# Writing out the engine loops, dropping jobs for a layer that does not exist, and moving two table switches

**Profiler page.** One profiled execution on the slowest core, in us unless ns is written; L12 is line 12 of the kernel. 1 busy time (PEld: TensorE's weight loads), 2 busy tenths in 40 slices (PEclk: granted clock), 3 DMA queues, 4 the chain that ended last, 5 costly groups with the idle time before them and its releaser, 6 DMA issues.

```text
span 1706.8 us, 26956 instructions
## 1 busy us (share of the span) xinstructions
PE 1607.5 (94%) x9434; PEld 1462.8 (86%) x9434; DVE 899.6 (53%) x1597; ACT 765.5 (45%) x1176; POOL 17.8 (1%) x39
## 2 busy tenths in 40 slices
PE   6799999998988899999989999999898889999996
PEld 2399989996966699989979998999696669998996
DVE  5655544336685655544336554533667565554433
ACT  2355544325535555543255544432552555554332
POOL 0000000000000000000000000000000000000000
PEclk9999999999999999999999999999999999999998
DMA  6833685345501433474343368534550144337331
GB/s 232 333 107 125 249 294 182 130 159 182 181 1 38 173 123 123 137 282 138 129 167 100 124 247 293 191 124 165 181 181 1 36 163 130 124 126 298 132 124 65
DMA packets 70613, 268.20 MB, mean 157 GB/s; under 512 B 9387, under 2 KB 10444, under 8 KB 69900
## 3 DMA queue, kind: packets, MB, share of 16 engines
q1 hardware_dynamic: 67164, 248.96, 41.7%
q0 software_dynamic: 3376, 18.35, 2.8%
HBM read 260.73 MB, written 6.55 MB: 157 GB/s over the span
## 4 chain that ended last, share of the span: by engine, by line
PE 87%; DVE 6%; issue 3%; DMA 2%; ACT 2%; POOL 0%; DVEq 0%; SPq 0%; ACTq 0%; POOLq 0%
PE bank L529 26%; PE bank L531 25%; PE bank L530 25%; PE bank L538 4%; PE bank L867 1%; PE bank L829 1%; DVE y L1271 1%; DMA w_m<-w_mod 1%; DVE rstd L1266 1%; PE bank L753 1%; PE bank L617 1%; DMA f_cst<-tneg 1%; DVE sb_s L1457 1%; ACT prob_t L1068 1%; PE bank L856 1%
## 5 line engine op out<-in xcount | busy, mean ns | idle before, releaser
L1207 DVE TENSOR_TENSOR w_lo<-w_raw,w_hi 128x1024 fp32r<-128x1024 f32 (+2 forms) x288 | 373.6, 1297 | 527.5 <-ACT w_hi L927 526.6
L529 PE MATMUL bank<-h_hi,w_hi 128*128 128x386 f32 (+1 forms) x1760 | 606.3, 344 | 1.3 <-DVE w_lo L1207 0.8
L531 PE MATMUL bank<-h_hi,w_lo 128*128 128x386 f32 (+1 forms) x1760 | 596.1, 339 | 0.0
L530 PE MATMUL bank<-h_lo,w_hi 128*128 128x386 f32 (+1 forms) x1760 | 595.5, 338 | 0.0
L927 ACT ACTIVATE w_hi<-w_raw 128x1024 fp32r<-128x1024 f32 (+2 forms) x288 | 322.1, 1118 | 528.2 <-PE bank L531 527.6
L529 PEld LDWEIGHTS bank<-h_hi,w_hi 128*128 128x128 f32 x1760 | 332.0, 189 | 20.9 <-issue 14.0
L530 PEld LDWEIGHTS bank<-h_lo,w_hi 128*128 128x128 f32 x1760 | 332.8, 189 | 1.2
L531 PEld LDWEIGHTS bank<-h_hi,w_lo 128*128 128x128 f32 x1760 | 332.3, 189 | 0.0
L530 PE MATMUL bank<-hid_lo,w_hi 128*128 128x384 f32 x704 | 238.4, 339 | 0.0
L529 PE MATMUL bank<-hid_hi,w_hi 128*128 128x384 f32 x704 | 238.4, 339 | 0.0
L531 PE MATMUL bank<-hid_hi,w_lo 128*128 128x384 f32 x704 | 238.4, 339 | 0.0
(11 more groups left out here) (194 smaller groups left out, 1123.5 us busy)
## 6 DMA issues: line engine op xcount, KB each, us to landing
w_raw<-w_gu SPq DMA_DIRECT2D x176, 512.0 KB, 3.3
w_m<-w_mod SPq DMA_DIRECT2D x160, 512.0 KB, 6.3
w_raw<-w_dn SPq DMA_DIRECT2D x64, 704.0 KB, 4.0
w_raw<-w_in SPq DMA_DIRECT2D x26, 512.0 KB, 3.4
w_raw<-w_out SPq DMA_DIRECT2D x16, 512.0 KB, 3.4
cst<-consts POOLq DMA_DIRECT2D x8, 688.0 KB, 5.9
spec<-f_spec POOLq DMA_DIRECT2D x2, 2304.0 KB, 8.2
spc<-spec POOLq DMA_DIRECT2D x8, 576.0 KB, 5.1
```

Of the source, the lines that this page charges most:

```text
L529: mm(out, w_hi[:, wn, c], rhs_hi, start=first, stop=False)
L530: mm(out, w_hi[:, wn, c], rhs_lo, start=False, stop=False)
L531: return mm(out, w_lo[s][:, c], rhs_hi, start=False, stop=last)
L1207: TT(w_lo[unit % RAW][:, 0:n], w_raw[unit % RAW][:, 0:n], w_hi[:, unit % HIS, 0:n], ALU.subtract).then_inc(unit_lo.sem, 1)
```

**Timings so far.**

- time, median of 3 runs: 1708.38 us (1708.3 to 1711.51)
- span of the profiled execution: 1706.8 us
- TensorE matmul busy: 1607.5 us (94%)
- VectorE busy: 899.6 us (53%)
- ScalarE busy: 765.5 us (45%)
- chain that ended last: TensorE 87%, VectorE 6%, issue 3%, DMA 2%, ScalarE 2%
- instruction queues q8 and q14: 0.57 MB and 0.31 MB
- granted TensorE clock, mean: 0.985

**Computes.**

```python
def rmsnorm(x, g):
    xf = x.astype(F32)
    y = xf * lax.rsqrt(jnp.mean(xf * xf, axis=-1, keepdims=True) + RMS_EPS)
    return (y * g.astype(F32)).astype(x.dtype)

def modulation(cvec, w, b):          # once for each layer, w is 1024 x 9216
    m = jax.nn.silu(cvec) @ w + b
    return m.reshape(m.shape[0], 1, N_SUB, 3, D_MODEL)

def swiglu(h, wg, wu, wd):           # 1024 -> 2816 -> 1024
    return (jax.nn.silu(h @ wg) * (h @ wu)) @ wd

def trunk_layer(x, m, latent, ...):
    h = rmsnorm(x, g[0]) * (1 + m[:, :, 0, 1]) + m[:, :, 0, 0]
    x = x + 0.5 * m[:, :, 0, 2] * rmsnorm(swiglu(h, wg[0], wu[0], wd[0]), g[1])
    h = rmsnorm(x, g[2]) * (1 + m[:, :, 1, 1]) + m[:, :, 1, 0]
    p = h @ w_in
...
    y = jnp.concatenate([y_f, y_h, y_a], axis=-1) @ w_out
    x = x + m[:, :, 1, 2] * rmsnorm(y, g[3])
    h = rmsnorm(x, g[4]) * (1 + m[:, :, 2, 1]) + m[:, :, 2, 0]
    x = x + 0.5 * m[:, :, 2, 2] * rmsnorm(swiglu(h, wg[1], wu[1], wd[1]), g[5])
    return x, k, v
```

**Patch.** The hardware loops (`Fori`) of all engines become loops of the program that writes the instructions, so each pass is written out and its counts are constants. In the last layer's second feed-forward block the two modulation jobs are no longer made: their loads, matmuls, transposes, copies and final additions go, and so do the coefficients of a third layer. And ScalarE gets a square root of one column ahead of the down projection and of the output projection; its result is overwritten by the real one.

```diff
             def ffn(layer, n):
                 first = ROUNDS - 1 - JOBS[n]
+                ahead = n == 0 or layer + 1 < DEPTH
...
-                with sp.Fori(1, first) as i:
+                for i in range(1, first):
                     gate_up(i)
-                gate_up(first, own=True)
-                with sp.Fori(first + 1, ROUNDS - 1) as i:
-                    gate_up(i, before=True, own=True)
-                gate_up(ROUNDS - 1, before=True)
+                gate_up(first, own=ahead)
+                for i in range(first + 1, ROUNDS - 1):
+                    gate_up(i, before=ahead, own=ahead)
+                gate_up(ROUNDS - 1, before=ahead)
...
-                with pe.Fori(first, ROUNDS - 1) as i:
-                    body(i, True)
+                for i in range(first, ROUNDS - 1):
+                    body(i, n == 0 or layer + 1 < DEPTH)
...
-            with act.Fori(0, DEPTH) as layer:
+            for layer in range(0, DEPTH):
                 pre_norm(layer, 0)
...
-                with act.Fori(0, ROUNDS - 1) as i:
+                for i in range(0, ROUNDS - 1):
                     tile_steps(i, 0)
                     tile_steps(i, 1)
 
                 tile_steps(ROUNDS - 1, 0)
                 tile_steps(ROUNDS - 1, 1)
                 act.wait_ge(coef_ready.sem, coef_ready.at(layer, 4 * n + 1))
+                A(sd[:, 0:1], epsc[:, :], ACT.Sqrt)
                 for t in range(KT):
...
             def project_out(layer):
                 act.wait_ge(coef_ready.sem, coef_ready.at(layer, 3))
                 act.wait_ge(kv_stored.sem, kv_stored.at(layer, 16))
+                A(sd[:, 0:1], epsc[:, :], ACT.Sqrt)
                 for t in range(OUTT):
...
-                with dve.Fori(first, ROUNDS - 1) as i:
-                    tile_steps(i, 0, True)
-                    tile_steps(i, 1, True)
+                ahead = n == 0 or layer + 1 < DEPTH
+                for i in range(first, ROUNDS - 1):
+                    tile_steps(i, 0, ahead or i == first)
+                    tile_steps(i, 1, ahead)
                 last = JOB_FFN[n] + JOBS[n] - 1
-                job_finish(layer * JL + (last + 3), layer * NMOD + (last + 2))
+                if ahead:
+                    job_finish(layer * JL + (last + 3), layer * NMOD + (last + 2))
...
                 if n == 0:
                     coefs(layer, 1)
-                else:
+                elif ahead:
                     coefs(layer + 1, 0)
```

More of the change, by code:

```diff
@@ L426, in round_job @@
                     else:
-                        job_loads(layer, i + (JOB_FFN[1] - first), DEPTH - 1, i - first, kts)
+                        job_loads(layer, i + (JOB_FFN[1] - first), layer + 1, i - first, kts)
                 def gate_up(i, before=False, own=False):
@@ L441, in ffn @@
                 norm_loads(layer, 2 * n, 1)
-                with sp.Fori(1, first) as i:
+                for i in range(1, first):
                     gate_up(i)
-                gate_up(first, own=True)
-                with sp.Fori(first + 1, ROUNDS - 1) as i:
-                    gate_up(i, before=True, own=True)
-                gate_up(ROUNDS - 1, before=True)
-                with sp.Fori(0, KT // 2) as i:
+                gate_up(first, own=ahead)
+                for i in range(first + 1, ROUNDS - 1):
+                    gate_up(i, before=ahead, own=ahead)
+                gate_up(ROUNDS - 1, before=ahead)
+                for i in range(0, KT // 2):
                     for u in range(4):
                         load_unit(layer, B_DN[n] + u, w_dn[layer, n, i * 2 + u // 2, u % 2], SLOT, r=i * 4)
-            with sp.Fori(0, DEPTH) as layer:
+            for layer in range(0, DEPTH):
                 ffn(layer, 0)
@@ L457, in _ @@
                 norm_loads(layer, 1, 1)
-                with sp.Fori(1, 3) as i:
+                for i in range(1, 3):
                     for u in range(4):
@@ L463, in _ @@
                     load_unit(layer, B_IN + 13 + j, w_in[layer, 13, :, a * P:b * P], (b - a) * P)
-                with sp.Fori(0, OUTT // 4) as i:
+                for i in range(0, OUTT // 4):
                     for u in range(4):
@@ L487, in _ @@
             pool.sem_inc(spec_free.sem, 1)
-            with pool.Fori(0, DEPTH) as layer:
+            for layer in range(0, DEPTH):
                 pool.wait_ge(spec_ready.sem, spec_ready.at(layer, 1))
@@ L566, in _ @@
             pe.wait_ge(const_ready.sem, 5)
-            with pe.Fori(0, DEPTH) as layer:
+            for layer in range(0, DEPTH):
                 pe.wait_ge(f_banks_free.sem, f_banks_free.at(layer, 0))
@@ L699, in ffn @@
                     body(0, False)
-                with pe.Fori(1, first) as i:
+                for i in range(1, first):
                     body(i, False)
                 norm_job_turn(layer, 2 * n)
-                with pe.Fori(first, ROUNDS - 1) as i:
-                    body(i, True)
+                for i in range(first, ROUNDS - 1):
+                    body(i, n == 0 or layer + 1 < DEPTH)
                 body(ROUNDS - 1, False)
-                with pe.Fori(0, KT // 2) as i:
+                for i in range(0, KT // 2):
                     for u in range(4):
@@ L735, in project_in @@
                     tile_of(B_IN + u, u, 0, range(KT), True, True)
-                with pe.Fori(1, 3) as i:
+                for i in range(1, 3):
                     for u in range(4):
@@ L871, in project_out @@
             def project_out(layer):
-                with pe.Fori(0, OUTT // 4) as i:
+                for i in range(0, OUTT // 4):
                     for u in range(4):
@@ L1015, in centre @@
                       scale=vconv[:, 3 * i + 1:3 * i + 2]).then_inc(conv0.sem, 1)
-                with act.Fori(0, 2) as i:
+                for i in range(0, 2):
                     for u in range(4):
@@ L1150, in _ @@
             trace["dve_head"] = ch.n
-            with dve.Fori(0, DEPTH) as layer:
+            for layer in range(0, DEPTH):
                 ch = Steps(layer, dve_steps[1], dve_steps[0])
@@ L1316, in tile_steps @@
                        ALU.subtract).then_inc(hid_lo_done.sem, 1)
-                with dve.Fori(0, first) as i:
+                for i in range(0, first):
                     tile_steps(i, 0, False)
                     tile_steps(i, 1, False)
-                with dve.Fori(first, ROUNDS - 1) as i:
-                    tile_steps(i, 0, True)
-                    tile_steps(i, 1, True)
+                ahead = n == 0 or layer + 1 < DEPTH
+                for i in range(first, ROUNDS - 1):
+                    tile_steps(i, 0, ahead or i == first)
+                    tile_steps(i, 1, ahead)
                 last = JOB_FFN[n] + JOBS[n] - 1
-                job_finish(layer * JL + (last + 3), layer * NMOD + (last + 2))
+                if ahead:
+                    job_finish(layer * JL + (last + 3), layer * NMOD + (last + 2))
                 tile_steps(ROUNDS - 1, 0, False)
@@ L1364, in scale @@
                     TT(prj[:, dst, PL], src[:, :, LAT], rs[:, :, LAT], ALU.mult).then_inc(in_scaled.sem, 1)
-                with dve.Fori(0, 2) as i:
+                for i in range(0, 2):
                     for u in range(4):
```

**Predicted.** The prediction took TensorE, busy 94% of the span, to bound the kernel. Four terms on the path, 8.4, 5.4, 2 and 1 us, sum to 16.8 us, giving 1691.5 us, 8 times in 10 between 1685 and 1700 us.

**Effect.** Change in run time: -1.1%.

The changed kernel takes 1690.24 us (median of 4 runs, 1688.17 to 1690.87) against 1708.39 us before. The ratio is 0.9891, with a 95% interval of 0.9878 to 0.9904: the change makes the kernel 18 us faster. The profiled execution's span went from 1706.8 to 1688.1 us.

A forecast was written before the change was run, and what follows sets the result against it.

The forecast's parts named there:

- Two jobs for an absent layer: On TensorE's path: each job takes two halves of 1.86 us plus a turn, about 4.2 us; two save 8.4 us.
- Six table loads ahead of the square root: At the post-norms: the square root can start about 0.9 us earlier each time, 5.4 us for six.
- The jump between the layers: At the loop over layers: VectorE's 3.05 us standstill delays work pacing TensorE; unit 1 could start 2 us earlier.
- ScalarE's 80 table loads in the rounds: In the rounds: two loads each go, about 103 us in sum, counted as nothing because ScalarE waits for TensorE.
- Fetching the written-out program: Strongest way to slower: TensorE stands still 3 us at some 30 places, about 1780 us; slower given 5%.
- The head: In the head: jumps and an exponential table load go, an estimated gain of 1 us.

**Why the prediction was right, and where it was incomplete.**

**The outcome.** The kernel got 18 us faster, forecast at 1691.5 us and measured at 1690.24. The main cause is the removed work of the two jobs on TensorE: 8.5 of the 18.7 us in the profiled executions. With both jobs made again, the last feed-forward block, taken from the reciprocal of the post-norm before it to its own, took 305.14 us in place of 296.61. The table switch is second, with 5.5 us.

**Two jobs for an absent layer, forecast 8.4 us.** Measured 8.5. In the rounds TensorE runs unit after unit without a gap (21.23 us of matmuls in a stretch of 21.23 us), so the two halves of a job, 1.86 us each, are added in full. With the turn of 0.22 us, rows gave 3.94 us for a job. The forecast said 4.2, and no row was named for the rest. The chain shows where it goes: the first matmul behind each half takes 0.37 us of it in place of 0.18.

**Six table loads ahead of the square root, forecast 0.9 us each, 5.4 us.** Measured 0.87 to 1.01 each, 5.5 us. With only the one-column square roots taken out again, the kernel is about 6 us slower. The size is not the 1.28 us of the load, since TensorE's last statistics matmuls run beside its first part. The Trainium skill ("ScalarE: Activation LUTs", section "What ACT_TABLE_LOAD costs") puts a switch at about 1283 ns of load and 1380 ns of drain. The trace agrees on the load, 1283 ns; of the drain it shows nothing here, as the square root starts 1.29 us after the load's start, and the measurement decides.

**The jump between the layers, forecast 2 us.** Measured 2.0. VectorE stood still for 3.05 us, and 2.0 of them reached the end. With VectorE's layer loop alone written out, the boundary became as short as in the changed kernel, though TensorE still waited 3.67 us at its own jump. TensorE's wait passes while VectorE still has the reciprocal and the updates of `x` to do; in the changed kernel TensorE has no jump there and waits for that update instead (4.3 us of idle time, ended by ScalarE's squares of `x`).

**ScalarE's 80 table loads in the rounds, forecast at nothing.** Right: with the loops inside the layers back in hardware, all 80 loads (103 us of work) and all register counts return, and the kernel takes 1690.21 us. From the first modulation half-job of a feed-forward block to the eighth it is 74.36 us with the loads and without.

**Fetching the written-out program, the way to slower.** The forecast named 3 us of standing still at some 30 places, 1780 us in all. It did not come. The instruction queues moved 1.45 MB in place of 0.88 MB, and the same stretch of rounds takes 74.36 us written out and as a loop. The Trainium skill ("Runtime: NRT & Kernel Launch", section "Instruction fetch mechanics") says that straight code is fetched ahead while it runs, and that a taken branch out of the pages held makes the engine wait. The trace agrees as far as it goes: idle time stood at the long jump, 3.05 us on VectorE, and none stands in the straight code of the rounds. That the 3.05 us are a fetch is not shown. In two kernels with all loops written out and the two jobs made, the last store landed 1.05 us late, which added to 1.4 us at the end; the changed kernel does not have this.

**The head, forecast 1 us: the term that was off.** It measured 1.63 us, and the forecast had no row behind it. ScalarE's exponential table load starts at 14.86 us in place of 17.89, ahead of a wait and no longer behind it, and VectorE's first filter pass starts 1.0 us earlier. Its second starts 2.1 us earlier (44.99 against 47.10 us). The load of a modulation weight on the chain then starts 2.7 us earlier and takes 10.30 us in place of 9.24, which leaves 1.6. In the four other kernels with the head written out the first modulation job of the first feed-forward block starts at 192.06 to 192.29 us, against 192.39 in the changed one and 194.02 before, so the head is worth 1.6 to 2.0 us.

**What the sum left out.** It held no term for TensorE's clock. In layer 2's attention eight matmuls took 4.54 us before, at a granted clock of 0.61 (a mix of 1.2 and 2.4 GHz), and 2.85 us after, at 1.00. These 1.7 us are part of the profiled gain, and no piece of the change does that work. The other way, 0.7 us went in small steps, most of it where TensorE starts again behind a post-norm: in the 12 us there its mean granted clock was 0.77 before and 0.74 after in the first such place, 0.84 and 0.79 in the second. So the forecast lies 1.3 us from the measured median partly by luck: of what it did not have, 1.7 us one way and 0.7 the other leave 1.0.

**Open.** In the profiled executions the low clock in that attention stands in the three kernels that have hardware loops inside the layers and in none of the four that have them written out. With one execution each, this may be chance. Executions of one kernel differ too: of ten with all loops written out, the jobs made and the switch left late, six took 1705.0 to 1705.3 us at a mean granted clock of 0.985 or 0.986, and four took 1707.0 to 1707.5 us at 0.983 or 0.984. The kernel with inner hardware loops and all else as changed has the low clock in its profile (the same eight matmuls took 4.14 us) and is as fast as the change: behind the first two post-norms its clock was higher (0.83 and 0.84 against 0.74 and 0.79), and from the first post-norm's reciprocal to the third's it took 489.81 us against 491.00. So how much of the median's 18 us is clock is not known.

**What to carry to other kernels.**

Price a piece of work by what the engine that sets the end does at that place: here 4 us of small matmuls between back-to-back units counted in full, and 103 us of table loads on an engine with slack counted for nothing. Look for ScalarE's function switches at the few places where the whole kernel waits for one square root, and put a one-column call of the function where the engine has time. Write out the outer loop, whose jump is long and stands in a serial stretch, before the inner ones, which here cost nothing.

**What was unexpected of the hardware.**

- The idle time at the layer jump was 3.05 us on VectorE and 4.08 us on TensorE, while the inner loops cost no time that a run could show: a stretch of their passes took 74.36 us in hardware loops and written out. Only VectorE's jump mattered, and 2.0 us of it.
- For the same eight matmuls after the same idle time of 2.12 us, TensorE's granted clock was 0.61 in one kernel and 1.00 in another.
